# A Conformer layer's weight splits moved within the gated products and the layer norm, and first taps moved to ScalarE

**Profile.** How to read it: one execution, slowest core, us unless ns; L and a number is a source line. 1 busy time by engine, 2 the same in 40 slices (tenths; PEclk the granted TensorE clock), 3 DMA queues, 4 the chain that set the end, 5 groups by cost and what they waited for, 6 DMA issues and landing times.

```text
span 1627.9 us, 22055 instructions
## 1 busy us (share of the span) xinstructions
PE 1572.6 (97%) x7712; PEld 1325.2 (81%) x7712; DVE 1287.1 (79%) x1499; ACT 1087.4 (67%) x1409; POOL 82.3 (5%) x106
## 2 busy tenths in 40 slices
PE   7999999998989997999999999999999999999997
PEld 7898888887988886888888888888888888888885
DVE  6846444545698655799999999999999998998997
ACT  6645434445566654778777777778778777777774
POOL 1501000000000000003000000000000000000200
PEclk9999999999999998999999999999999999999999
DMA  9544454554420345697999999999999999999993
GB/s 380 189 147 169 181 185 180 209 201 166 156 104 27 142 155 233 255 377 260 376 382 372 385 372 367 386 376 375 377 377 374 376 374 380 371 381 376 393 396 130
DMA packets 66588, 464.51 MB, mean 285 GB/s; under 512 B 7376, under 2 KB 7520, under 8 KB 12384
## 3 DMA queue, kind: packets, MB, share of 16 engines
q1 hardware_dynamic: 62160, 447.98, 71.6%
q0 software_dynamic: 4096, 14.69, 2.3%
q10 hardware_dynamic: 272, 1.05, 0.2%
HBM read 457.91 MB, written 5.78 MB: 285 GB/s over the span
## 4 chain that ended last, share of the span: by engine, by line
PE 58%; issue 31%; DVE 6%; POOL 2%; ACT 1%; DMA 1%; POOLq 0%; DVEq 0%; ACTq 0%
PE ps L315 56%; DVE buf_b L1093 3%; PE ps L1484 1%; DVE w_lo L299 1%; POOL buf_k L420 1%; PE ps L1602 0%; POOL stat L409 0%; DMA buf_b<-mem 0%; PE ps L1311 0%; DMA row<-rows 0%; POOL stat L406 0%; PE ps L1593 0%; DVE res L883 0%; DVE buf_b L961 0%; PE ps L1550 0%
## 5 line engine op out<-in xcount | busy, mean ns | idle before, releaser
L299 DVE TENSOR_TENSOR w_lo<-raw,w_hi 128x1024 fp32r<-128x1024 f32 x838 | 982.5, 1222 | 196.0 <-ACT w_hi L292 195.2
L292 ACT ACTIVATE w_hi<-raw 128x1024 fp32r<-128x1024 f32 x838 | 842.5, 1056 | 325.7 <-PE ps L315 319.2
L315 PE MATMUL ps<-w_hi,xt_hi 128*128 128x512 f32 x1552 | 614.1, 396 | 2.4 <-DVE xt_lo L1121 1.8
L315 PE MATMUL ps<-w_lo,xt_hi 128*128 128x512 f32 x1552 | 605.9, 390 | 0.0
L315 PE MATMUL ps<-w_hi,xt_lo 128*128 128x512 f32 x1552 | 604.2, 389 | 0.0
L315 PEld LDWEIGHTS ps<-w_hi,xt_hi 128*128 128x128 f32 x1552 | 291.4, 188 | 67.7 <-issue 5.6
L315 PEld LDWEIGHTS ps<-w_lo,xt_hi 128*128 128x128 f32 x1552 | 291.3, 188 | 62.3
L315 PEld LDWEIGHTS ps<-w_hi,xt_lo 128*128 128x128 f32 x1552 | 291.7, 188 | 58.1
L315 PE MATMUL ps<-w_hi,hn_hi 128*128 128x512 f32 (+1 forms) x304 | 117.3, 386 | 3.1 <-DVE hn_lo L865 1.7
L315 PE MATMUL ps<-w_lo,hn_hi 128*128 128x512 f32 (+1 forms) x304 | 116.6, 384 | 0.0
L315 PE MATMUL ps<-w_hi,hn_lo 128*128 128x512 f32 (+1 forms) x304 | 116.6, 384 | 0.0
(11 more groups left out here) (227 smaller groups left out, 1048.7 us busy)
## 6 DMA issues: line engine op xcount, KB each, us to landing
raw<-stream SPq DMA_DIRECT2D x419, 1024.0 KB, 6.8
row<-rows POOLq DMA_DIRECT2D x10, 512.0 KB, 4.2
y_rows<-buf_b POOLq DMA_DIRECT2D x7, 512.0 KB, 6.6
buf_b<-mem SPq DMA_DIRECT2D x2, 1024.0 KB, 6.0
res<-x SPq DMA_DIRECT2D x1, 1024.0 KB, 12.9
buf_a<-stream SPq DMA_DIRECT2D x1, 1024.0 KB, 6.9
buf_v<-stream SPq DMA_DIRECT2D x1, 1024.0 KB, 8.9
buf_b<-stream SPq DMA_DIRECT2D x1, 1024.0 KB, 4.7
```

The costliest lines, as they stand in the source:

```text
L292: nc.scalar.activation(w_hi[:, r % SPLIT, o], source(u, early)[:, o], ACT.Copy).then_inc(s_hi, 1)
L299: ins = nc.vector.tensor_tensor(w_lo[:, r % SPLIT, o], source(u, early)[:, o], w_hi[:, r % SPLIT, o].bitcast(F32), ALU.subtract)
L315: mm = nc.tensor.matmul(out_ap, lhs, rhs, start=start and i == 0, stop=stop and i == 2)
```

**Starting point.**

| | before |
|---|---|
| time, median of 3 | 1629.1 us |
| the profiled execution | 1629.74 us |
| its span | 1627.9 us |
| TensorE busy | 1572.6 us (97%) |
| VectorE busy | 1287.1 us (79%) |
| ScalarE busy | 1087.4 us (67%) |
| wait of the convolution's first matmul on VectorE | 4.5 us |
| wait of the mean's last matmuls on VectorE | 0.4 us |

**Computes.**

```python
def conv_module(h, pw1_w, pw1_b, dw_w, dw_b, ln_g, ln_b, pw2_w, pw2_b):
    D = h.shape[-1]
    a = h @ pw1_w + pw1_b
    u = a[..., :D] * jax.nn.sigmoid(a[..., D:])
    u_pad = jnp.pad(u, ((0, 0), (CONV_WIDTH - 1, 0), (0, 0)))      # CONV_WIDTH = 31
    v = lax.conv_general_dilated(
        u_pad, dw_w[:, None, :], window_strides=(1,), padding="VALID",
        dimension_numbers=("NWC", "WIO", "NWC"), feature_group_count=D) + dw_b
    v = jax.nn.silu(layer_norm(v, ln_g, ln_b))
    return v @ pw2_w + pw2_b
```

**Patch.** Of each gated product the split of a unit ahead now stands behind the sigmoid (ScalarE) and the gate (VectorE), and the loop stops after the first unit of `v1a`. The second unit of `v1a` and the first of `pw2` are split ahead of the squares on ScalarE, and behind the subtraction of the mean on VectorE; the second of `pw2` amid VectorE's output loop. The first tap of chunks 0 to 4 is made on ScalarE. The first convolution on TensorE waits for seven gates, not for eight, and the three use PSUM banks 5, 6, 7 in this order. The diff, without the line that declares the semaphore `s_tap`:

```diff
@@ -236,7 +236,7 @@
 
         def conv_bank(n):
 
-            return ps[:, (6, 7, 5)[n], 0:S]
+            return ps[:, (5, 6, 7)[n], 0:S]
 
         def gain(name, c):
             return col[:, COL[name] + c:COL[name] + c + 1]
@@ -737,16 +737,21 @@
 
             diagonals(0, DIAGS)
             for c in range(NC):
-                ahead(U["pw1"] + c + 1 + SPLIT)
                 act.wait_ge(s_used, U["pw1"] + c + 1)
                 if c >= 2:
                     act.wait_ge(s_u, c - 1)
                 nc.scalar.activation(sg_glu[:, c % 2, :], ps[:, 5 + 2 * (c % 2), 0:S], ACT.Sigmoid,
                                      bias=gain("pw1_b", NC + c)).then_inc(s_sg, 1)
+                if 1 <= c <= PE_CHUNKS[0]:
+                    act.wait_ge(s_u, c)
+                    nc.scalar.activation(chan_b[:, c - 1, :], conv_u[:, c - 1, 0:S], ACT.Identity, scale=gain("dw_w", c - 1),
+                                         bias=gain("dw_b", c - 1)).then_inc(s_tap, 1)
+                ahead(min(U["pw1"] + c + 1 + SPLIT, U["v1a"] + 1))
             for n, c in enumerate(PE_CHUNKS):
                 diagonals(max(DIAGS, TAPS * n + DIAGS), min(TAPS * len(PE_CHUNKS), TAPS * (n + 1) + DIAGS))
                 act.wait_ge(s_dused, TAPS * (n + 1))
                 nc.scalar.activation(chan_b[:, c, :], conv_bank(n), ACT.Identity, bias=gain("dw_b", c)).then_inc(s_cb, 1)
+            ahead(U["pw2"] + 1)
             for c in range(NC):
                 act.wait_ge(s_xc, c + 1)
                 nc.scalar.activation(chan_c[:, c, :], chan_b[:, c, :], ACT.Square).then_inc(s_vq, 1)
@@ -1072,7 +1077,7 @@
                 nc.vector.scalar_tensor_tensor(out=conv_u[:, c, CPAD:], in0=ps[:, 4 + 2 * (c % 2), 0:S], scalar=gain("pw1_b", c),
                                                in1=sg_glu[:, c % 2, :], op0=ALU.add, op1=ALU.mult).then_inc(s_u, 1)
 
-            tap_at = [0, 0, 0]
+            tap_at = [0, 1, 0]
 
             def taps(n):
 
@@ -1082,34 +1087,34 @@
                     if g == len(GROUPS):
                         return
                     group = GROUPS[g]
-                    dve.wait_ge(s_u, group[-1] + 1)
+                    if j == 1:
+                        dve.wait_ge(s_u, group[-1] + 1)
                     for i in group:
                         k = COL["dw_w"] + j * NC + i
                         w, v, u = col[:, k:k + 1], chan_b[:, i, :], conv_u[:, i, j:j + S]
-                        if j == 0:
-                            ins = nc.vector.tensor_scalar(v, u, w, gain("dw_b", i), ALU.mult, ALU.add)
+                        if j == 1:
+                            dve.wait_ge(s_tap, i + 1)
                         else:
                             dve.wait_ge(s_cv, done - len(group) + 1)
-                            ins = nc.vector.scalar_tensor_tensor(out=v, in0=u, scalar=w, in1=v, op0=ALU.mult, op1=ALU.add)
-                        ins.then_inc(s_cv, 1)
+                        nc.vector.scalar_tensor_tensor(out=v, in0=u, scalar=w, in1=v, op0=ALU.mult, op1=ALU.add).then_inc(s_cv, 1)
                         done += 1
-                    tap_at[:] = (g, j + 1, done) if j + 1 < TAPS else (g + 1, 0, done)
+                    tap_at[:] = (g, j + 1, done) if j + 1 < TAPS else (g + 1, 1, done)
 
             dve.wait_ge(s_pad, 2)
             for c in range(NC):
-                ahead(U["pw1"] + c + 1 + SPLIT)
                 gated_unit(c)
+                ahead(min(U["pw1"] + c + 1 + SPLIT, U["v1a"] + 1))
                 if c >= 2:
                     taps(TAPS_PW1)
             taps(TAPS * len(GROUPS))
             dve.wait_ge(s_ln, 1)
             nc.vector.tensor_scalar(ln_row[:, 0, :], ps[:, 4, 0:S], -1.0 / D, None, ALU.mult).then_inc(s_mu, 1)
             dve.wait_ge(s_mu, 1)
-            dve.wait_ge(s_cv, TAPS * sum(len(g) for g in GROUPS))
+            dve.wait_ge(s_cv, (TAPS - 1) * sum(len(g) for g in GROUPS))
             dve.wait_ge(s_cb, len(PE_CHUNKS))
             for c in range(NC):
                 nc.vector.tensor_tensor(chan_b[:, c, :], chan_b[:, c, :], ln_row[:, 0, :], ALU.add).then_inc(s_xc, 1)
-            ahead(U["pw2"] + 2)
+            ahead(U["pw2"] + 1)
             dve.wait_ge(s_vs, 1)
             nc.vector.reciprocal(ln_row[:, 0, :], ln_row[:, 1, :]).then_inc(s_mu, 1)
             dve.wait_ge(s_mu, 2)
@@ -1117,6 +1122,8 @@
                 dve.wait_ge(s_xc, c + 1)
                 nc.vector.tensor_tensor(chan_b[:, c, :], chan_b[:, c, :], ln_row[:, 0, :], ALU.mult).then_inc(s_ly, 1)
             for c in range(NC):
+                if c == NC // 2:
+                    ahead(U["pw2"] + 2)
                 dve.wait_ge(s_xth, NC * XT["z"] + c + 1)
                 nc.vector.tensor_tensor(xtl[:, c, :], chan_c[:, c, :], xth[:, c, :].bitcast(F32), ALU.subtract).then_inc(s_xtl, 1)
             ahead(U["pw2"] + 3 + SPLIT)
@@ -1527,9 +1534,10 @@
                 if c >= 2:
                     pe.wait_ge(s_u, c - 1)
                 chan_unit(U["pw1"] + c, (4 + 2 * (c % 2), 5 + 2 * (c % 2)), XT["mix1"] if c == 0 else None)
-            pe.wait_ge(s_u, NC)
             for i in range(TAPS * len(PE_CHUNKS)):
                 n, j = i // TAPS, i % TAPS
+                if j == 0:
+                    pe.wait_ge(s_u, (NC - 1, NC, NC)[n])
                 pe.wait_ge(s_diag, i + 1)
                 mm = nc.tensor.matmul(conv_bank(n), diags[:, i % DIAGS, :], conv_u[:, PE_CHUNKS[n], j:j + S], start=j == 0,
                                       stop=j == TAPS - 1)
@@ -1541,7 +1549,7 @@
                     pe.wait_ge(s_cb, PE_CHUNKS.index(c) + 1)
                 else:
                     g = [c in group for group in GROUPS].index(True)
-                    pe.wait_ge(s_cv, TAPS * sum(len(group) for group in GROUPS[:g + 1]))
+                    pe.wait_ge(s_cv, (TAPS - 1) * sum(len(group) for group in GROUPS[:g + 1]))
                 mm = nc.tensor.matmul(ps[:, 4, 0:S], ones[:, :], chan_b[:, c, :], start=c == order[0], stop=c == order[-1])
             mm.then_inc(s_ln, 1)
             half_values(U["v1a"], 6, hnh, hnl, (0,))
```

More of the change, by code:

```diff
@@ L198, in build @@
         s_stash = [sem(f"s_stash{i}") for i in range(STASH)]
-        s_tab, s_lt, s_tot = sem("s_tab"), sem("s_lt"), sem("s_tot")
+        s_tab, s_lt, s_tot, s_tap = sem("s_tab"), sem("s_lt"), sem("s_tot"), sem("s_tap")
         s_fin, s_out = sem("s_fin"), sem("s_out")
```

**Outcome.** Run time stayed within half a per cent, down by 0.24%.

The changed kernel takes 1625.45 us (median of 8) against 1629.18 us (median of 8): ratio 0.9976, 95% interval 0.9967 to 0.9984, so about 3.9 us or 0.24% faster. The profiled execution has a span of 1623.5 us against 1627.9 us.

A forecast was written before the change was run, and what follows sets the result against it. VectorE was taken to set the pace up to the end of the taps. A last gate 3.3 us earlier and five fewer taps (1.75 us) give about 5.0 us, all kept: 1624.1 us, range 1622.4 to 1626.2.

The forecast's parts named there:

- VectorE ends last in the convolution: Before the change, VectorE's taps end at 511.82, TensorE's convolution at 509.34; the layer norm and all behind hang on 511.82.
- 3.3 was forecast: Last gate on VectorE: with no split ahead of the sigmoid, it begins at 462.7 instead of 466.04, 3.3 us earlier.
- 1.75 was: VectorE's taps behind the last gate: 110 are left instead of 115, and five cost 1.75 us.
- TensorE only follow: TensorE's convolution starts at 462.1 without its 4.49 us wait and ends near 502, ahead of VectorE, which stays last.
- the 40 us that were forecast: TensorE's convolution takes about 40 us instead of 42.77 once the wait ahead of it is gone.
- The 2.6 us that the prediction put on the slow clock: In the convolution's five microseconds after its wait, the granted clock averaged 0.57, said to cost about 2.6 us of 42.77.
- The moved splits fit: Two units' splits, 2.36 us each, fit in 7.55 us on VectorE between the mean's subtraction and the reciprocal.
- a third into the output loop without harm: The third moved split, amid VectorE's output loop, ends about 2 us before TensorE needs it.
- all 5.0 us reach the end: The taps' 5.0 us gain should reach the kernel's end, since all behind is released by the same work.
- the forecast of 1624.1: Whole kernel: 1624.1 us, range 1622.4 to 1626.2; faster by over 0.2% given 0.84.

**Why the prediction was right, and where its sum fell short.**

**The main cause: VectorE's taps end 5.1 us earlier.** This makes the kernel faster. The prediction said that VectorE ends last in the convolution, and that the weight split ahead of the last gate and five first taps are what the change takes off its path. Counted from the end of the last gated product, the taps ended at 49.65 us before and at 44.52 us after. Two terms make it up, by the two profiles: the last gate begins 3.87 us behind that product before (466.04 - 462.17) and 0.50 us after (461.75 - 461.25), so 3.37 us earlier where 3.3 was forecast; the taps behind it take 43.62 us instead of 45.38 (511.82 - 466.44), so 1.76 us where 1.75 was. The lines of before that show the two splits, ScalarE's and VectorE's, and where the taps behind the gate begin:

```profile
462.17 2.00 ACT L292 ACTIVATE w_hi<-raw 128x1024 fp32r<-128x1024 f32 x2 [3.39 <-PE ps L315]
...
463.77 2.35 DVE L299 TENSOR_TENSOR w_lo<-raw,w_hi 128x1024 fp32r<-128x1024 f32 x2
...
466.44 8.78 DVE L1093 SCALAR_TENSOR_TENSOR buf_b<-buf_a,col,buf_b 128x256 f32<-128x256 f32 x22
```

ScalarE's sigmoid began at 464.08, behind its split. The Trainium skill ("TensorE: Matmul & The Clock Gate", section "Architectural detail: the array is 16× 32×32, not 1× 128×128") says of VectorE's and ScalarE's queues that they are "strict FIFO"; the trace of before agrees: the last sigmoid ended at 464.54, and its gate began at 466.04, when VectorE's split ahead of it ended.

**TensorE's part gains nothing by itself.** The prediction had TensorE only follow, with VectorE still last. With the early start of the convolution alone the kernel took 1632.1 us against 1629.8: the taps ended at 49.64 us as before, TensorE waited 7.47 us for them, and its clock fell in that wait. The convolution took the 40 us that were forecast (40.33, from 42.77), with no slow clock in it. The 2.6 us that the prediction put on the slow clock do not come out of its own row (5 us at 0.57 lose 2.15 us); what went was 2.44 us.

**But the parts need each other.** With only the first taps moved, the kernel took 1628.1 us: the taps ended 1.9 us earlier but the product behind the layer norm, `pw2`, began only 0.62 us earlier, because the convolution on TensorE then ended last. With all but the moved taps it took 1629.2 us, 3.4 us earlier at the taps' end and 0.3 us earlier where the attention's result is added, as the clock fell twice on the way. VectorE's two parts without TensorE's early start were not run.

**The moved splits fit.** The prediction placed two units' splits into the 7.55 us between the mean's subtraction and the reciprocal, where VectorE had one split and 5.19 us idle, and a third into the output loop without harm. The two left 2.99 us idle ahead of the reciprocal, and the way from the taps' end to `pw2` stayed at 17.80 us (17.82 before). With the third split in its place, `pw2` was read 22.0 us behind its start in the changed kernel's second profile, where the clock stayed up there (22.1 before).

**The term that was mis-sized: that all 5.0 us reach the end.** The prediction's step was that everything behind is released by the same work, so the gain is kept. It held TensorE's clock behind the taps as given, and looked at the clock only where the change removes a wait: it had the convolution end near 502 and the taps at 506.8, and put no price on the new wait between them (2.29 us, with ten matmuls of the mean done first). The gain measured was 3.9 us (1625.45 against 1629.18; 2.6 to 5.4 us by the interval), and the forecast of 1624.1 was 1.35 us too low, inside its range. In each of the two profiles of the changed kernel the granted clock fell to its lower level, 1.2 GHz, for about 3 us, in one at the start of `pw2` and in the other in the attention. Each fall cost about 1.6 us: `pw2` was read 23.7 us behind its start instead of 22.1, and the attention's result was added at 167.07 us behind the last gated product instead of 165.49. The 165.49 us are those of a kernel with TensorE's waits in the layer norm and the attention filled with matmuls whose results are used nowhere. In its one profile no fall came there and the attention's result was 5.2 us ahead of the kernel before; it took 1624.3 us beside 1625.5 us for the changed kernel on the same chip, and 1629.4 us before, so there the forecast 5 us did reach the end. With only the layer norm's waits filled, the fall was in the attention and the time was 1625.6 us. That the filling gains is shown by the profiles; by the times alone the two intervals overlap. Whether each execution of the changed kernel has one such fall is open, as only two were profiled.

The two profiles of the changed kernel have their fall some 70 us apart, in one and the same program. The Trainium skill ("TensorE: Matmul & The Clock Gate", section "What's actually happening") says of the slow matmuls at a kernel's start that their number is "run-variable" for one and the same kernel. The two profiles show a like variation for a fall amid the kernel.

**What to carry to other kernels.**

Work that is not needed yet belongs behind the instruction that another engine waits for, and its price then depends on the idle time at its new place: here a second unit's split of 2.3 us went in beside one that stood there already, into 5.2 us of idle time, and cost nothing. When two engines finish nearly together, speed them up together: TensorE's early start alone cost 2.3 us, as the taps ended no earlier and the clock fell while TensorE waited for them; the moved taps alone brought the product behind the layer norm 0.6 us forward in the profile (1.7 us by the medians, with an interval of 0.5 to 3.6 us), as TensorE was then last. Read the clock behind every new wait of TensorE, not only where a wait goes away.

**What the runs showed of the hardware.**

The clock fell behind short waits, and not each time. In the changed kernel's first profile TensorE stood 2.29 us, worked 15.9 us, stood 1.80 us, and its clock fell about 1.3 us into the next product (0.50 from 525.00 to 527.00). In the kernel before the same product followed a wait of 1.81 us with none but 0.38 us ahead of it, and the clock stayed; but in the changed kernel's second profile it stayed there too, behind waits of 2.31 and 1.81 us, so the lengths of these waits alone do not tell whether it falls. In the attention it fell behind three waits of 0.66, 0.86 and 0.70 us in that second profile, and behind the same three waits neither in the first nor in the kernel before.

In these profiles a fall had a price where TensorE was last, and none where it was not. In the kernel before, the clock averaged 0.57 for five microseconds of the convolution and TensorE still ended ahead of VectorE; with the convolution started early alone, TensorE waited 7.47 us, and the fall in that wait lay on the path: 19.5 us from the taps' end to `pw2` (510.47 to 530.01), 17.8 us before.
